# The first block's instructions in another order, its copies shared anew between VectorE and ScalarE, and the first out-projection taken by token tile

### Which function is being tuned?

```python
def reference(x, ...):                     # x: 256 tokens x 1024, f32
    x = first_block(x, ...)
    return second_block(x, ...)

def first_block(x, ...):
    u = rmsnorm(h, g_attn)
    c_q, c_kv, k_r, q_s, k_s, v_s = split(u @ w_in)
    q = rmsnorm(c_q, g_cq) @ w_uq          # 8 heads, 64 plain + 32 rotary
    kv = rmsnorm(c_kv, g_ckv) @ w_ukv
    o_m, o_s = mixer_heads(...)            # softmax heads, stick-breaking heads
    mixed = concat(rmsnorm(o_m, g_out_mla), rmsnorm(o_s, g_out_sb))
    h = h + mixed @ w_o
    h = h + moe(rmsnorm(h, g_moe), w_router, ...)   # 32 experts, best 4 of each token
    ...
    return rmsnorm(h, g_final)
```

### Which lines change?

The transposes of the first token tile of x are issued ahead of the wait for the second tile. Three k steps of one a-row bank are issued ahead of the stick-breaking scores, the rest behind them, and the small table product behind the a rows. The low-rank rows are no longer divided by their root before the transposes: the factor is applied where the up-projections are copied out of PSUM. VectorE takes up the second half of the stick sums earlier; the third and fourth copy of the k heads go from VectorE to ScalarE, one copy of the softmax weights from ScalarE to VectorE. ScalarE puts the hi part of two weight blocks elsewhere and issues the last stick Exp between the second and third copy of the stick weights. The out-projection's last two weight blocks run by token tile, with the transposes for the router between them. The banks are numbered to fit.

```diff
...
                 pair_free[s] = (s_pair, n_pair)
+        pair14 = pair_free[14]
         pair_free[14] = BK.filled(U_gath[NE // 4 - 1, 3])
...
             xv = I["x"][0].rearrange("(t p) d -> p t d", p=P)
-            for t in range(2):
-                e.dma_start(h[:, t, :], xv[:, t, :]).then_inc(s_x[t], 16)
+            e.dma_start(h[:, 0, :], xv[:, 0, :]).then_inc(s_x[0], 16)
             e.dma_start(staged[0][1], staged[0][2]).then_inc(s_stage[3], 16)
+            e.dma_start(h[:, 1, :], xv[:, 1, :]).then_inc(s_x[1], 16)
             for n, (dst, src, i, before, _) in enumerate(loads):
...
                     split(6)
+            prime(ACT.Ln)
+            split(7)
             for i in range(2):
...
                 e.activation(l_two[i], l_two[i], ACT.Ln, bias=1.0).then_inc(logs, 1)
-                split(7 + i)
             for t in range(2):
...
                              scale=r0[:, t:t + 1]).then_inc(taken[U_a[t][0][0]], 1)
+            split(8)
             for a, b_ in ((0, 384), (384, 640)):
...
             e.activation(halved(10)[0][:, 1], loads[SPL[10]][0][:, 1], ACT.Copy).then_inc(s_hi, 1)
+            split(11)
             for t in range(2):
...
                 e.activation(vs[:, t, :], whole(U_v[t]), ACT.Copy, scale=r0[:, t:t + 1]).then_inc(taken[U_v[t][0]], 1)
-            split(11)
             e.wait_ge(sticks, 1)
...
                     e.wait_ge(*BK.filled(U_uq[t][c]))
-                    e.activation(qrow[:, t, c * 384:(c + 1) * 384], whole(U_uq[t][c], 384),
-                                 ACT.Copy).then_inc(taken[U_uq[t][c][0]], 1)
+                    e.wait_ge(*normed["c", 0])
+                    e.activation(qrow[:, t, c * 384:(c + 1) * 384], whole(U_uq[t][c], 384), ACT.Copy,
+                                 scale=rs[:, t:t + 1]).then_inc(taken[U_uq[t][c][0]], 1)
             split(12)
...
                     src = ps[:, U_ukv[t][c][0], :].rearrange("p (h d) -> p h d", h=4)
-                    e.activation(vh[:, t, 4 * c:4 * c + 4, :], src[:, :, 64:128],
-                                 ACT.Copy).then_inc(taken[U_ukv[t][c][0]], 1)
-            for dst, uses in ((qT, U_hq), (kT, U_hk)):
-                for i in (1, 3):
+                    e.activation(vh[:, t, 4 * c:4 * c + 4, :], src[:, :, 64:128], ACT.Copy,
+                                 scale=rs[:, 2 + t:3 + t]).then_inc(taken[U_ukv[t][c][0]], 1)
+            for dst, uses, banks in ((qT, U_hq, (1, 3)), (kT, U_hk, range(4))):
+                for i in banks:
                     e.wait_ge(*BK.filled(uses[i]))
...
                                  ACT.Copy).then_inc(taken[uses[i][0]], 1)
-            for a in range(2):
-                e.wait_ge(sticks, 2 + a)
-                e.activation(pairs_of(L1, a), pairs_of(L1, a), ACT.Exp).then_inc(weights, 1)
+            e.wait_ge(sticks, 2)
+            e.activation(pairs_of(L1, 0), pairs_of(L1, 0), ACT.Exp).then_inc(weights, 1)
             split(13)
...
-            for g, x in enumerate(U_wl):
+            def weights_in(g):
+                x = U_wl[g]
                 e.wait_ge(*BK.filled(x))
                 e.activation(Z[:, g * 512:(g + 1) * 512], whole(x), ACT.Copy).then_inc(taken[x[0]], 1)
+            for g in range(2):
+                weights_in(g)
+            e.wait_ge(sticks, 3)
+            e.activation(pairs_of(L1, 1), pairs_of(L1, 1), ACT.Exp).then_inc(weights, 1)
+            for g in range(2, 6):
+                weights_in(g)
             for c in range(16):
...
                 e.activation(st, st, ACT.Exp, bias=mx[:, c:c + 1], accum_out=rsum[:, c:c + 1]).then_inc(exps1, 1)
-            for g in (1, 3, 5):
+            for g in (3, 5):
                 e.wait_ge(*BK.filled(U_wm[g]))
...
                 e.wait_ge(s_scale, t + 1)
+                e.wait_ge(*pair14)
                 e.activation(uhi[:, t, c].rearrange("q (i p) -> q i p", i=4), by_rows(h[:, t, c]), ACT.Copy,
...
             split(6)
-            above = stick_above(0)
             split(7)
...
                                 ALU.mult).then_inc(taken[U_a[t][1][0]], 1)
+            above = stick_above(0)
+            stick_scans(0, range(4), above)
             split(8)
-            stick_scans(0, range(4), above)
-            over_root("c", 1, 0, 4)
-            for a, b_ in ((0, 384), (384, 640)):
-                for t in range(2):
-                    c = 2 * (a > 0) + t
-                    x = e.tensor_scalar(prow[:, t, a:b_], prow[:, t, a:b_], rs[:, c:c + 1], None, ALU.mult)
-            x.then_inc(normed.sem, 1)
+            summed = stick_scans(0, range(4, 8), above)
+            above = stick_above(1)
+            e.wait_ge(*roots["c", 1])
+            e.reciprocal(rs[:, 0:4], rs[:, 0:4]).then_inc(normed.sem, 1)
             split(9)
-            summed = stick_scans(0, range(4, 8), above)
             parts("c", U_cT, *xin, 5, lambda k: col("g_cq", k) if k < 3 else col("g_ckv", k - 3))
...
             e.tensor_tensor(lo[:, 1], loads[SPL[10]][0][:, 1], hi[:, 1].bitcast(F32), ALU.subtract).then_inc(s_lo, 1)
-            above = stick_above(1)
             split(11)
...
             stick_scans(1, (0, 1), above)
+            e.wait_ge(*normed["c", 0])
             for t in range(2):
...
                     src = ps[:, U_ukv[t][c][0], :].rearrange("p (h d) -> p h d", h=4)
-                    e.tensor_copy(kh[:, t, 4 * c:4 * c + 4, 0:64], src[:, :, 0:64]).then_inc(s_kh, 1)
+                    e.tensor_scalar(kh[:, t, 4 * c:4 * c + 4, 0:64], src[:, :, 0:64], rs[:, 2 + t:3 + t], None,
+                                    ALU.mult).then_inc(s_kh, 1)
             def heads_in(dst, uses, i):
...
             heads_in(qT, U_hq, 2)
-            heads_in(kT, U_hk, 0)
             summed = stick_scans(1, (4, 5), above)
-            heads_in(kT, U_hk, 2)
             stick_end_pairs(0, summed)
...
             split(12)
-            split(13)
             e.wait_ge(s_skew, 16)
...
                 e.tensor_copy(sbh[:, t, :], whole(U_so[t])).then_inc(taken[U_so[t][0]], 1)
+            def weights_in(g):
+                e.wait_ge(*BK.filled(U_wm[g]))
+                e.tensor_copy(PT[:, g * 512:(g + 1) * 512], whole(U_wm[g])).then_inc(taken[U_wm[g][0]], 1)
+            weights_in(0)
+            weights_in(1)
             e.wait_ge(exps1, 16)
...
             sums_done = own.now()
-            for g in (0, 2, 4):
-                e.wait_ge(*BK.filled(U_wm[g]))
-                e.tensor_copy(PT[:, g * 512:(g + 1) * 512], whole(U_wm[g])).then_inc(taken[U_wm[g][0]], 1)
+            weights_in(2)
+            weights_in(4)
+            split(13)
             over_root("sb", 0, 2, 2)
...
+            def rows_part(s, ks, t, n, uses, x_ready, last):
+                hi, lo = halved(s)
+                e.wait_ge(*lo_done(s))
+                use, c = uses[t][n], slice(n * 512, (n + 1) * 512)
+                for i, k in enumerate(ks):
+                    e.wait_ge(*x_ready(k))
+                    y = mm3(whole(use), [z[:, k, t * P:(t + 1) * P] for z in xin], (hi[:, i, c], lo[:, i, c]), False,
+                            last and k == ks[-1], True)
+                if last:
+                    y.then_inc(full[use[0]], 1)
+                return y
             def rows_first(s, ks, uses, x_hi_ready, x_ready, part_free):
...
             e.wait_ge(*pool["ident", 0])
+            for x in U_xT:
+                claim(x)
+            def x_turned(t, i):
+                for j in range(2):
+                    k = 2 * i + j
+                    y = e.transpose(ps[:, U_xT[i][0], j * T + t * P:j * T + (t + 1) * P], h[:, t, k * P:(k + 1) * P],
+                                    ident[:, :])
+                return y
+            e.wait_ge(s_x[0], 16)
+            for i in range(4):
+                x_turned(0, i)
             e.wait_ge(s_stage[3], 16)
             e.transpose(whole(U_c3, 8), stage[0:8, 3, :], ident[0:8, 0:8]).then_inc(full[U_c3[0]], 1)
-            for t in range(2):
-                e.wait_ge(s_x[t], 16)
+            e.wait_ge(s_x[1], 16)
             for i in range(4):
-                turned(U_xT[i], h, 2 * i, 2)
+                x_turned(1, i).then_inc(full[U_xT[i][0]], 1)
             claim(U_qk[0])
...
+            def a_rows(s, k, t, c):
+                hi, lo = halved(s)
+                a, b_ = ((0, 384), (384, 672))[c]
+                use, i = U_a[t][c], k - 3 * (s - 4)
+                if k == 0:
+                    claim(use)
+                y = mm3(whole(use, b_ - a), [z[:, k, t * P:(t + 1) * P] for z in xin], (hi[:, i, a:b_], lo[:, i, a:b_]),
+                        k == 0, k == KD - 1, True)
+                if k == KD - 1:
+                    y.then_inc(full[use[0]], 1)
+                return y
+            e.wait_ge(*lo_done(4))
+            for k in range(3):
+                a_rows(4, k, 0, 0)
             for x in U_qk:
...
             pair_scores(qsT, ksT, U_z0, U_z1)
+            for t, c in ((0, 1), (1, 0), (1, 1)):
+                for k in range(3):
```

(68 more changed lines are left out.)

### What did one profiled run look like?

One profiled execution on the slowest core, in us unless ns is written; L12 is line 12 of the kernel. 1 busy time (PEld: TensorE's weight loads), 2 busy tenths in 40 slices (PEclk: granted clock), 3 DMA queues, 4 the chain that ended last, 5 costly groups with the idle time before them and its releaser, 6 DMA issues.

```text
span 1412.9 us, 16571 instructions
## 1 busy us (share of the span) xinstructions
PE 1285.8 (91%) x6969; PEld 738.8 (52%) x6969; DVE 489.1 (35%) x735; ACT 400.7 (28%) x641; POOL 59.0 (4%) x115
## 2 busy tenths in 40 slices
PE   7989999999999889988888888888888999899998
PEld 7878543333333333333333333333324898799986
DVE  5795412111211112111121111211113777777765
ACT  5674312100111001110010100101003756755554
POOL 4001000000000000000000000000000510000000
PEclk9998899999999999999999999999999999999999
DMA  9437699999999999999999999999999964355520
GB/s 341 166 125 293 228 383 428 430 425 429 427 426 429 427 429 427 427 428 428 426 428 428 427 428 428 427 427 429 427 427 374 264 222 142 126 182 184 189 103 30
DMA packets 78474, 480.79 MB, mean 340 GB/s; under 512 B 5504, under 2 KB 40475, under 8 KB 53568
## 3 DMA queue, kind: packets, MB, share of 16 engines
q1 hardware_dynamic: 75904, 474.76, 82.9%
q0 software_dynamic: 2496, 4.96, 1.6%
HBM read 478.39 MB, written 1.31 MB: 340 GB/s over the span
## 4 chain that ended last, share of the span: by engine, by line
PE 51%; DMA 40%; DVE 4%; ACT 3%; issue 1%; DVEq 0%; SPq 0%; ACTq 0%
DMA arena<-in_w_dn_dram 38%; PE ps L1937 23%; PE ps L2333 11%; PE ps L2293 10%; DMA ring<-in_w_dn_dram 2%; PE ps L2260 1%; PE ps L2349 1%; DVE W L1224 1%; PE ps L1945 1%; PE ps L2450 1%; ACT arena L898 0%; PE ps L2217 0%; ACT arena L947 0%; PE ps L2304 0%; ACT W L766 0%
## 5 line engine op out<-in xcount | busy, mean ns | idle before, releaser
L2293 PE MATMUL ps<-ring,arena 128*64 128x512 f32 x1392 | 315.3, 597 | 11.8 <-DMA ring<-in_w_gu_dram 11.8
L2293 PEld LDWEIGHTS ps<-ring,arena 128*64 128x64 f32 x1392 | 98.7, 137 | 207.9 <-issue 175.4
L1937 PE MATMUL ps<-X,W 128*128 128x256 f32 x1560 | 189.1, 283 | 2.0 <-DVE W L1230 1.7
L1937 PEld LDWEIGHTS ps<-X,W 128*128 128x128 f32 x1560 | 187.8, 192 | 3.1 <-DVE W L1230 2.2
L1573 DVE TENSOR_SCALAR arena<-ps 128x512 f32<-128x512 f32 x32 | 22.1, 692 | 478.3 <-PE ps L2293 478.3
L1937 PE MATMUL ps<-W,X 128*128 128x512 f32 (+2 forms) x780 | 172.7, 381 | 3.8 <-DVE W L1224 1.9
L1224 DVE TENSOR_TENSOR W<-ring,W 128x2048 fp32r<-128x2048 f32 (+2 forms) x64 | 144.9, 2265 | 75.3 <-ACT W L766 75.3
L2333 PE MATMUL ps<-ring,arena 128*64 128x512 f32 x648 | 145.9, 595 | 22.9 <-DMA ring<-in_w_dn_dram 22.9
L1937 PEld LDWEIGHTS ps<-W,X 128*128 128x128 f32 x780 | 142.1, 188 | 31.8 <-DVE W L1224 4.0
L2293 PE MATMUL ps<-arena 128*64 128x512 f32 x656 | 150.5, 601 | 0.0
L960 ACT ACTIVATE arena<-arena 128x512 f32<-128x512 f32 x32 | 20.2, 631 | 459.3 <-DVE arena L1573 459.3
(11 more groups left out here) (348 smaller groups left out, 996.6 us busy)
## 6 DMA issues: line engine op xcount, KB each, us to landing
ring<-in_w_gu_dram SPq DMA_DIRECT2D x87, 2048.0 KB, 22.4
ring<-in_w_dn_dram SPq DMA_DIRECT2D x40, 2048.0 KB, 24.9
arena<-in_w_gu_dram SPq DMA_DIRECT2D x39, 2048.0 KB, 20.6
arena<-in_w_dn_dram SPq DMA_DIRECT2D x23, 2048.0 KB, 25.6
ring<-in_w_up_dram SPq DMA_DIRECT2D x22, 1024.0 KB, 5.1
ring<-in_w_in_dram SPq DMA_DIRECT2D x15, 1024.0 KB, 12.9
ring<-in_w_down_dram SPq DMA_DIRECT2D x11, 1024.0 KB, 4.9
ring<-in_w_o_dram SPq DMA_DIRECT2D x4, 1024.0 KB, 5.0
```

The source lines that it names most:

```text
L1937: y = e.matmul(o, l, r, start=start and i == 0, stop=stop and i == 2)
L2293: y = e.matmul(ps[c * 64:c * 64 + 64, use[0], :], xs[:, k, c0:c0 + CAP], w[:, half * D + c * 512:half * D + (c + 1) * 512], start=False, s ...
```

### How long did it take before?

| | |
|---|---|
| time, median of three | 1414.38 us |
| the profiled execution | 1414.68 us, span 1412.9 us |
| busy: PE / VectorE / ScalarE / POOL | 1285.8 / 489.1 / 400.7 / 59.0 us |
| HBM read | 478.39 MB |
| chain that ended last | PE 51%, DMA 40%, VectorE 4%, ScalarE 3% |
| expert loads (2048 KB), issue to landing | 20.6 to 25.6 us |

### Did it help?

Change in run time: -0.33%.

The changed kernel takes 1408.86 us, the median of six runs (1408.09 to 1409.99), against 1413.6 us of the kernel before in six runs (1412.0 to 1415.29): a ratio of 0.9967 with a 95% interval of 0.9957 to 0.9977, or 4.7 us of medians. A ratio given here is not the quotient of the two medians beside it and can differ from it by up to 0.1%. The profiled execution after took 1409.99 us with a span of 1408.3 us. Both profiled executions lie about 1.1 us above their medians, so that their difference in span, 4.6 us, stands for the difference in time.

The account below looks back on a forecast made before the run. The prediction took a chain hopping between engines, not one full engine, as the bound of the changed part. Exponentials 3.8 us and opening 0.5 us made 4.3 us, plus 1 us for the clock: 1409.0 us, range 1404.0 to 1412.5 us.

Parts of the forecast that it names:

- The exponentials begin 3.8 us earlier, half by VectorE's relief, half by what ScalarE no longer does behind the last stick Exp: First block, softmax: maxima 1.9 us earlier, and 1.9 us counted from ScalarE's moved split and copies; together 3.8 us.
- VectorE's part: First block: VectorE loses 2.7 us of work, about 0.8 us becomes waits for ScalarE, so row maxima come 1.9 us earlier.
- The row of three head copies of which the forecast took two thirds: VectorE, first block: two k-head copies leave it, counted as two thirds of 2.11 us, or 1.4 us.
- ScalarE's part: Behind the last stick Exp: split and two copies leave the gap, 1.90 + 1.0 us, of which only 1.9 us counts.
- The new opening gains 0.5 us: Kernel's opening: half of the x transposes go ahead of the second tile, put at 0.5 us gained.
- The clock gives 1 us: Granted clock 0.72 between 107 and 125 us: a shorter gap before it could keep some; 1 us added.
- The out-projection by token tile changes nothing: Out-projection: transposes overlap, but VectorE takes both tiles' copies before ranking the first, so ranking ends no earlier; counted as nothing.
- What the first block gains reaches the end whole: Experts' stream starts when TensorE frees its first slots, so the first block's 4.3 us reaches the end whole.
- The fear that ScalarE, with more copies, would become the chain: ScalarE holds the up-projections back, longer gaps keep TensorE's clock low: about 1418 us; chance of slower 0.05.

### Why was the prediction right, and where its steps were not?

The main cause of the 4.7 us is the new sharing and order of the copies between ScalarE and VectorE around the softmax scores (the k-head copies of banks 0 and 2 go from VectorE to ScalarE, a weight block's split and two stick-weight copies go ahead of the last stick Exp on ScalarE, one softmax-weight copy goes to VectorE). Put into the kernel before by itself it gave 1408.75 against 1413.63 us (0.9970, interval 0.9960 to 0.9980), the whole change 0.9967; with it taken out of the changed kernel the time was 1416.11 us, none of the gain left (1.0012, interval 0.9999 to 1.0025).

The moves ahead of the exponentials are needed: with them alone put back the kernel took 1415.49 us, and the gain was lost as well (1.0023, interval 1.0011 to 1.0035). Which of them carries how much, and whether they suffice without the last one, was not tried.

The forecast of 1409.0 us stands 0.1 us from the measured 1408.86, but that is partly luck. It started from 1414.38 us, where six runs of the kernel before give 1413.6, and in its sum misses cancel. It had 3.8 us from earlier exponentials, 0.5 from the opening, 1 from the clock and nothing from the out-projection, 5.3 us in all. In the profiled executions the exponentials began 2.7 us earlier, the opening's loss included, the stretch from there to the out-projection took 3.9 us less, the one from there to the first gather 1.1 us more (35.2 instead of 34.1 us), and 0.9 us more were lost up to the end: 4.6 us.

- *The exponentials begin 3.8 us earlier, half by VectorE's relief, half by what ScalarE no longer does behind the last stick Exp: right, at an equal opening.* They began at 96.29 instead of 99.01 us, 2.7 us earlier; with the old opening put back they began at 94.79, 4.2 us earlier. VectorE's part was 1.9 us by the forecast: the first row maxima were ready at 94.75 instead of 97.07 us with the old opening, 2.3 us earlier, and at 96.25 with the new one, 0.8 us earlier. (The row of three head copies of which the forecast took two thirds holds one of the two k-head copies only; the other stands apart at 86.75 us with 0.66 us, so the 1.4 us are right.) ScalarE's part came as forecast: its first exponential had stood 1.9 us behind the maxima that it needs, and now stands 0.04 us behind them. Of the 4.2 us the copies alone gave 2.9 (96.09); what the change does ahead of them (the a rows before the stick scores, the undivided low-rank rows, the earlier stick sums) gave the other 1.3 us, by the two executions with the old opening (96.09 - 94.79).

- *The new opening gains 0.5 us: wrong in sign.* The first 96 products ended at 25.13 instead of 23.67 us. TensorE's timeline before and then after (start, length, engine, source line, operation, tiles, count, idle time before and what ended it):

```profile
10.56 1.76 PE L1937 MATMUL ps<-X,W 128*128 128x256 f32 x12 [0.77 <-DVE W L1230]
...
13.27 10.40 PE L1937 MATMUL ps<-X,W 128*128 128x256 f32 x84 [0.94 <-DVE W L1230]
```

```profile
10.73 14.40 PE L1952 MATMUL ps<-X,W 128*128 128x256 f32 x96 [1.92 <-DVE W L1243]
```

The step that failed took earlier transposes for earlier products. The first products wait for VectorE's part of the first weight block's split (line L1230, after L1243), and that part stands behind the first copies of transposed x out of PSUM. Such a copy takes both tiles, so it cannot begin before the second tile is transposed, whichever order the transposes have. ScalarE's first copy, before and then after:

```profile
7.46 0.84 ACT L778 ACTIVATE X<-ps,cols 128x256 fp32r<-128x256 f32 x2 [3.50 <-PE ps L1945]
```

```profile
7.64 0.84 ACT L780 ACTIVATE X<-ps,cols 128x256 fp32r<-128x256 f32 x2 [3.68 <-PE ps L2066]
```

The transposes now end earlier, and TensorE stands idle for 1.92 us instead of 0.77 ahead of the products, which then run slowly for longer: between 11 and 12 us 6 are issued after, 10 before. The first 96 take 14.40 us instead of 13.11 (13.27 + 10.40 - 10.56). In the three other executions with the new opening the products also began later, at 11.36 to 12.02 us, since the second tile, whose load now stands behind the gains' rows, kept its transposes waiting for 0.60 to 1.25 us; with the old opening they began at 10.54 to 10.56 us in all four.

- *The clock gives 1 us: right in kind, too small.* In the kernel before the granted clock fell to 0.50 at about 108.5 us, behind TensorE's waits for the exponentials, and in the changed kernel it stayed at 1.00. From the first exponential to the out-projection it took 14.8 us instead of 18.7. When TensorE's waits in the kernel before were filled with transposes, no copy moved, the clock stayed and it took 15.1 us: 3.6 of the 3.9 us come with the clock. Over many executions less of it is seen: that run gained only 1.2 us in the medians (1411.73 against 1412.96 us). The mean granted clock of whole executions hardly rose with the change, from 0.986 (24 executions) to 0.987 (six), though the changed kernel's profile has no fall in this stretch; at an equal mean of 0.987 or 0.988 the medians are 1412.41 us (ten executions before) and 1408.31 us (four after), 4.1 us apart. So the change does not pay by a higher clock over the whole execution. How much of the 4.7 us the clock of this one stretch brings stays open; that the copies bring the whole does not.

- *The out-projection by token tile changes nothing: wrong, it costs in the trace.* From the out-projection to the first gather the changed kernel took 35.2 us, and 32.7 us with the old order put back. The 2.5 us have two parts of about 1.2 us each. The first is that the first tile's eight transposes for the router now stand within the out-projection, 1.03 us of TensorE, and its last bank begins to be added 24.4 us behind its start instead of 23.1 us. TensorE's timeline after:

```profile
131.67 1.03 PE L2275 MATMUL ps<-ident,h 128*128 128x128 f32 x8
```

For the second part the forecast had the reason, that VectorE takes both tiles' transposed copies before it ranks the first tile, but not what it adds up to: the second tile's copy now waits for transposes that TensorE issues behind the first tile's router. VectorE's timeline after:

```profile
136.29 0.69 DVE L1511 COPY arena<-ps 128x512 f32<-128x512 f32 x1
138.62 0.69 DVE L1511 COPY arena<-ps 128x512 f32<-128x512 f32 x1 [1.64 <-PE ps L2275]
...
140.28 0.26 DVE L1541 SCALAR_TENSOR_TENSOR arena<-ps,sm 128x32 f32<-128x32 f32 x1
```

The first tile's logits are read 4.8 us after the last out-projection bank began to be added (135.49 us), against 3.6 us in the kernel before (144.93 - 141.38) and with the old order put back. From the logits to the gather it is 6.0 us in either order. This loss and that of the opening put the first gather 2.5 us behind that of the copies alone (146.31 against 143.83). In the time they are not shown: the whole change and the copies alone took 1408.86 and 1408.75 us, and with either loss undone it was 1408.7 to 1408.8.

- *What the first block gains reaches the end whole: about right for the change as a whole, not shown for a gain of 1 to 3 us.* The lead was 5.5 us at the first gather, 6.7 at the last experts and 4.6 at the end. In the profiled executions of all eight kernels the span ends 1261.1 to 1263.4 us behind the first gather, so the rest of the execution can take or give back 2.3 us. One place that differs lies in the second block, which the change does not touch. TensorE's timelines there, before and then after:

```profile
1218.97 0.71 PE L2008 MATMUL ps<-X,W 128*128 128x256 f32 x4 [0.72 <-ACT X L1167]
1219.91 5.53 PE L2008 MATMUL ps<-X,W 128*128 128x256 f32 x44 [0.23 <-ACT X L1167]
```

```profile
1212.09 8.68 PE L2036 MATMUL ps<-X,W 128*128 128x256 f32 x48 [0.47 <-ACT X L1180]
```

The same 48 products took 6.5 us before (1219.91 + 5.53 - 1218.97) and 8.7 after: the granted clock was back at 1.00 by 1218 us in the one, ahead of the products, and stayed at 0.50 until 1218 us, 6 us into the products, in the other. The place is only a part of the spread: without these products it is still 2.0 us over the eight executions.

The fear that ScalarE, with more copies, would become the chain and lead to 1418 us did not come true: it began its exponentials on the maxima.

### What carries over to other kernels?

Where two engines hand work to each other, look for what the engine that comes last still does between its input and its output: here a 1.9 us split and two copies could go into a gap ahead, and together with two copies fewer for VectorE that let the exponentials begin 2.9 us earlier and gave the whole gain, where the reordering of TensorE gave nothing that the time shows. Idle time of TensorE has a second price beside its length, the clock of what follows, so a step that closes its gaps can pay more than the gaps measure (3.6 us in the trace, 1.2 us in the medians), and an earlier piece of work that only widens a gap behind it can cost. Put a large change's parts in one at a time: here one part gave the whole gain, and two others lost 1.5 and about 2 us in the trace that no median of the whole could show. Compare executions at an equal mean granted clock too, and see where the profiled one stands among them before its trace is taken for the kernel's.

### What did the runs show of the hardware that was not expected?

The same gap does not always lower the clock. With all the copies put back TensorE waited 0.69 and 1.22 us around the last stick weights, and the granted clock fell to 0.50 at about 96.5 us; in the kernel before it waited the same 0.69 and 1.22 us there, kept 1.00, and fell at 108.5 us behind the next waits. TensorE's timeline with the copies put back, and then in the kernel before:

```profile
94.21 1.06 PE L2215 MATMUL ps<-ident,arena 128*128 128x128 f32 x8 [0.69 <-ACT arena L893]
96.50 3.65 PE L2225 MATMUL ps<-arena 128*128 128x64 f32 x16 [1.22 <-ACT arena L900]
```

```profile
94.58 1.06 PE L2164 MATMUL ps<-ident,arena 128*128 128x128 f32 x8 [0.69 <-ACT arena L888]
96.86 1.97 PE L2174 MATMUL ps<-arena 128*128 128x64 f32 x16 [1.22 <-ACT arena L894]
```

The same sixteen products took 3.65 us in the one and 1.97 us in the other. In the second block the clock came back at about 1218 us in the kernel before, ahead of the 48 products, and in the changed kernel only 6 us into them. The Trainium skill, page "TensorE: Matmul & The Clock Gate", section "What's actually happening", says that the clock gate follows a monitor of TensorE's activity that runs freely and is not restarted by the kernel, so that the moment of a change of clock varies with where the work happens to fall. The traces agree as far as they go: equal waits met a fall in one execution and none in another, and the 48 products took 8.7 us in one and 6.5 us in the other. That the moment is set by such a monitor no run here shows.

Executions of one kernel spread with their mean granted clock. With the copies put back, four at 0.986 to 0.987 took 1412.98 to 1414.25 us and six at 0.981 to 0.985 took 1415.90 to 1418.19 us. Of 24 executions of the kernel before, the nine at 0.985 or lower have a median of 1414.34 us, the seven at 0.988 or higher one of 1412.24 us.

The granted clock's column reads 1.00 in the opening of both kernels, while the products of 128x256 come at 6 per us (between 11 and 12 us after) or 10 per us (the same stretch before). In the second block of the changed kernel products of that shape come at 6 per us where the column reads 0.50 (1214 to 1216 us) and at 9.5 per us where it reads 1.00 (1220 to 1222 us). So the rate in the changed kernel's opening is that of a granted clock of 0.50, and there the issue rate tells the clock better than the column.
